# Moving the value transposes of a gated recurrence into the projection stream, and re-spacing the two streams

### What is the reference?

```python
def hgrn2_mixer(h, lower_bound, w_in, gnorm_w, w_out):
    proj = h @ w_in
    q, f, i, z = jnp.split(proj, [...], axis=-1)        # 8 heads, keys and values of 128
    q = jax.nn.silu(q)
    log_f = jnp.logaddexp(jnp.log(lb), jnp.log1p(-lb) + jax.nn.log_sigmoid(f))
    k = -jnp.expm1(log_f)
    o = chunked_gated_recurrence(q, k, v=i, log_f)
    o = o * lax.rsqrt(jnp.mean(o * o, axis=-1, keepdims=True) + NORM_EPS) * gnorm_w
    return (o * jax.nn.silu(z)) @ w_out
# with, for each head and token:  S = S * exp(log_f) + k^T v ;  o = q S
```

### What was edited?

The transposes of the values (`vt`) and ScalarE's copy of them leave the back and become the last call of the front; their PSUM bank is now taken from the front's ring. On every engine the numbers of empty calls change, and the declared counts go from 32 and 28 to 36 and 23. The arithmetic is the same.

```diff
-    Fpe = k.steps("front_products", "q", "z", "f", "v")
-    Fa = k.steps("front_scalar", "thq", "thz", "thf", "lg", "v", "dx")
+    Fpe = k.steps("front_products", "q", "z", "f", "v", "vt")
+    Fa = k.steps("front_scalar", "thq", "thz", "thf", "lg", "v", "dx", "vt")
...
-            merge((front(u + 1) if u + 1 < UN else None, 32), (back(u), 28))
+            merge((front(u + 1) if u + 1 < UN else None, 36), (back(u), 23))
 # TensorE, front
             yield from project(1, "f", u)
-            yield
+            for _ in range(4):
+                yield
             yield from project(2, "v", u)
+            yield
+            b, before = fb.take("vt", u)
+            pe.wait_ge(*Fa.by("v", u))
+            if before is not None:
+                pe.wait_ge(*taken_front(*before))
+            for j in range(4):
+                sl = slice(j * P, (j + 1) * P)
+                ins = pe.transpose(b[:, sl], th(u, 2)[:, sl], k.c("ident"))
+            ins.then_inc(*Fpe.did("vt"))
             yield
 # TensorE, back: the same block is removed after "diag"; then, from "kt" on
             ins.then_inc(*Bpe.did("kt"))
-            for _ in range(4):
-                yield
+            yield
+            yield
             b, before = kb.take("ds", u)
             pe.wait_ge(*Bv.by("kt", u))
-            pe.wait_ge(*Ba.by("vt", u))
+            pe.wait_ge(*Fa.by("vt", u))
...
             ins.then_inc(*Bpe.did("ds"))
-            for _ in range(3):
-                yield
+            yield
             b, before = kb.take("o", u)
 # ScalarE, front
-            yield
+            for _ in range(4):
+                yield
             yield from project("v", u)
...
             act(a, e0_at, e0_at, ACT.Exp).then_inc(*Fa.did("dx"))
             yield
+            a.wait_ge(*Fpe.by("vt", u))
+            act(a, v_at[u % 2], fb.at("vt", u), ACT.Copy).then_inc(*Fa.did("vt"))
+            yield
 # ScalarE, back: one yield and the copy of "vt" are removed; ahead of the square
-            for _ in range(9):
+            for _ in range(5):
                 yield
 # GpSimd: the same 4 yields ahead of "v", one more behind the differences; back: one less, and 12 -> 8
 # VectorE, front, between the scan and the halves of level 0
-            for _ in range(5):
+            yield
+            for _ in range(7):
                 yield
             v.wait_ge(*Fa.by("dx", u))
             v.wait_ge(*Fv.by("k", u))
             halves(u, 0, e0_at, e0_at, Fv, "e1", "e2")
             yield
+            yield
 # VectorE, back: one yield less after "diag"
             v.tensor_copy(kt_at, kb.at("kt", u)).then_inc(*Bv.did("kt"))
-            for _ in range(4):
-                yield
+            yield
+            yield
             bs = kb.at("ds", u)
...
-            for _ in range(7):
+            for _ in range(5):
                 yield
             v.wait_ge(*Ba.by("rs", u))
```

More of the change, by code:

```diff
@@ L1054, in recurrence @@
     set_a = k.steps("bounds_exp", "l0", "l1")
-    Fpe = k.steps("front_products", "q", "z", "f", "v")
-    Fa = k.steps("front_scalar", "thq", "thz", "thf", "lg", "v", "dx")
+    Fpe = k.steps("front_products", "q", "z", "f", "v", "vt")
+    Fa = k.steps("front_scalar", "thq", "thz", "thf", "lg", "v", "dx", "vt")
     Fv = k.steps("front_vector", "q", "z", "k", "b", "e1", "e2")
     Fp = k.steps("front_pool", "d")
-    Bpe = k.steps("back_products", "diag", "vt", *(f"l{l}" for l in range(LEVELS)), "kt", "ds", "o", "norm")
-    Ba = k.steps("back_scalar", "dx1", "dx2", "vt", *(f"dx{l}" for l in range(3, 7)), "eb", "dk", "sq", "ln", "rs")
+    Bpe = k.steps("back_products", "diag", *(f"l{l}" for l in range(LEVELS)), "kt", "ds", "o", "norm")
+    Ba = k.steps("back_scalar", *(f"dx{l}" for l in range(1, 6)), "dx6", "eb", "dk", "sq", "ln", "rs")
     Bv = k.steps("back_vector", "e1_1", "e2_1", "diag", *(x for l in range(5) for x in (f"e1_{l + 2}", f"e2_{l + 2}", f"s{l}")),
@@ L1065, in taken_front @@
     def taken_front(kind, u):
-        at = {"q": (Fv, "q"), "z": (Fv, "z"), "f": (Fa, "thf"), "v": (Fa, "v")}
+        at = {"q": (Fv, "q"), "z": (Fv, "z"), "f": (Fa, "thf"), "v": (Fa, "v"), "vt": (Fa, "vt")}
         s, name = at[kind]
@@ L1070, in taken_back @@
     def taken_back(kind, u):
-        at = {"diag": (Bv, "diag"), "vt": (Ba, "vt"), "kt": (Bv, "kt"), "ds": (Bv, "st3"), "o": (Bv, "on"), "norm": (Ba, "ln")}
+        at = {"diag": (Bv, "diag"), "kt": (Bv, "kt"), "ds": (Bv, "st3"), "o": (Bv, "on"), "norm": (Ba, "ln")}
         s, name = at[kind] if kind in at else (Bv, kind)
@@ L1127, in front @@
             yield from project(1, "f", u)
+            for _ in range(4):
+                yield
+            yield from project(2, "v", u)
             yield
-            yield from project(2, "v", u)
+            b, before = fb.take("vt", u)
[6 more added lines that the diff above has]
+            ins.then_inc(*Fpe.did("vt"))
             yield
@@ L1276, in front @@
             if u:
-                a.wait_ge(*Bpe.by("vt", u - 1))
+                a.wait_ge(*Fpe.by("vt", u - 1))
             k.tanh(th(u, 1), fb.at("z", u), scale=0.5).then_inc(*Fa.did("thz"))
@@ L1309, in back @@
                     yield
-                    if l == 0:
-                        a.wait_ge(*Bpe.by("vt", u))
-                        act(a, v_at[u % 2], kb.at("vt", u), ACT.Copy).then_inc(*Ba.did("vt"))
                 elif l + 2 == LEVELS:
@@ L1398, in back @@
                 yield
-            for _ in range(12):
+            for _ in range(8):
                 yield
```

### What does the profiler show before the change?

How to read it: one execution, slowest core, us unless ns; L and a number is a source line. 1 busy time by engine, 2 the same in 40 slices (tenths; PEclk the granted TensorE clock), 3 DMA queues, 4 the chain that set the end, 5 groups by cost and what they waited for, 6 DMA issues and landing times.

```text
span 4035.6 us, 78395 instructions
## 1 busy us (share of the span) xinstructions
PE 3672.4 (91%) x32928; PEld 2778.9 (69%) x32928; DVE 2030.2 (50%) x4568; ACT 1589.1 (39%) x2978; POOL 1124.2 (28%) x1214
## 2 busy tenths in 40 slices
PE   7999979898899998999997979999999996888889
PEld 4555547686677776777775857777776774777777
DVE  4655652344555556555554435655666664233222
ACT  2444441222444444444443334444444443344332
POOL 0000001131444443444442323222222320333232
PEclk9999989899999999999998989999999998999999
DMA  3000000222111010101102331111111113222132
GB/s 121 27 1 1 1 11 21 73 84 97 31 32 32 27 37 22 38 27 32 32 22 79 128 126 45 38 41 41 39 39 39 39 29 121 63 63 63 43 115 88
DMA packets 220093, 202.64 MB, mean 50 GB/s; under 512 B 7072, under 2 KB 191840, under 8 KB 219744
## 3 DMA queue, kind: packets, MB, share of 16 engines
q1 hardware_dynamic: 219744, 197.62, 15.6%
HBM read 164.04 MB, written 33.55 MB: 49 GB/s over the span
## 4 chain that ended last, share of the span: by engine, by line
PE 71%; DVE 9%; issue 6%; ACT 5%; POOL 5%; DMA 3%; SPq 1%; DVEq 0%; POOLq 0%; ACTq 0%
PE bank L193 17%; PE bank L195 15%; PE bank L194 15%; PE bank L447 4%; PE bank L1173 2%; POOL arena_cut L1345 2%; ACT arena L187 2%; PE bank L2232 2%; DMA arena<-in_rec_w_in 2%; DVE arena L685 2%; PE bank L2243 1%; PE bank L487 1%; ACT arena_cut L187 1%; ACT arena L188 1%; PE bank L311 1%
## 5 line engine op out<-in xcount | busy, mean ns | idle before, releaser
L194 PE MATMUL bank<-hT_cut,arena_cut 128*128 128x512 f32 x2080 | 835.1, 401 | 0.0
L193 PE MATMUL bank<-hT_cut,arena_cut 128*128 128x512 f32 x1112 | 518.8, 467 | 41.5 <-POOL arena_cut L1868 27.9
L187 ACT ACTIVATE arena<-bank 128x512 f32<-128x512 f32 (+1 forms) x584 | 311.7, 570 | 607.6 <-PE bank L195 461.8
L187 ACT ACTIVATE arena<-arena 128x512 f32<-128x512 f32 (+3 forms) x690 | 361.3, 550 | 294.1 <-POOL arena L1357 208.3
L194 PEld LDWEIGHTS bank<-hT_cut,arena_cut 128*128 128x128 f32 x2080 | 404.4, 194 | 79.9 <-issue 19.3
L195 PE MATMUL bank<-hT_cut,arena_cut 128*128 128x512 f32 x1112 | 446.7, 402 | 0.0
L193 PE MATMUL bank<-arena_cut,hT_cut 128*128 128x512 f32 (+1 forms) x960 | 363.3, 378 | 61.0 <-POOL oT_cut L949 61.0
L188 ACT ACTIVATE arena<-arena 128x256 f32<-128x256 f32 (+2 forms) x336 | 210.1, 626 | 511.8 <-DVE arena L177 276.7
L193 PE MATMUL bank<-oT_cut,arena_cut 128*128 128x512 f32 x712 | 322.9, 453 | 55.8 <-DVE hT_cut L1413 23.3
L194 PE MATMUL bank<-arena_cut,hT_cut 128*128 128x512 f32 (+1 forms) x960 | 359.2, 374 | 0.0
L2501 POOL TENSOR_TENSOR arena_cut<-arena,arena_cut 128x256 fp32r<-128x256 f32 x272 | 224.0, 854 | 477.5 <-ACT arena_cut L187 477.5
(11 more groups left out here) (237 smaller groups left out, 7064.4 us busy)
## 6 DMA issues: line engine op xcount, KB each, us to landing
arena<-in_w_in SPq DMA_DIRECT2D x100, 512.0 KB, 3.8
arena<-in_rec_w_in SPq DMA_DIRECT2D x64, 512.0 KB, 4.0
x_after<-arena SPq DMA_DIRECT2D x32, 512.0 KB, 2.6
arena<-x_after SPq DMA_DIRECT2D x32, 512.0 KB, 4.2
oT<-in_x SPq DMA_DIRECT2D x16, 512.0 KB, 3.4
arena<-in_x SPq DMA_DIRECT2D x16, 512.0 KB, 3.5
h_after<-hT SPq DMA_DIRECT2D x4, 2048.0 KB, 7.7
hT<-h_after SPq DMA_DIRECT2D x4, 2048.0 KB, 16.7
```

What stands on the lines that cost most here:

```text
L187: return e.activation(out, a, f, bias=bias, scale=scale)
L193: pe.matmul(out, a[0], b[0], start=start, stop=False)
L194: pe.matmul(out, a[0], b[1], start=False, stop=False)
```

### What were the times without the change?

| | before |
|---|---|
| median of 3 runs | 4036.9 us (4034.14 to 4038.19) |
| the profiled execution | 4036.9 us, span 4035.6 us |
| TensorE (PE) busy | 3672.4 us, 91% |
| VectorE (DVE), ScalarE (ACT), GpSimd (POOL) busy | 50%, 39%, 28% |
| granted TensorE clock, mean | 0.956 |
| recurrence stage, 1050 to 2150 us | PE busy 1047.0 of 1100 us |

### What was expected?

The prediction took TensorE to set the recurrence's time; 80 us added less 58 us removed made the kernel about 20 us slower, 4056 us, with a range of 4012 to 4095 us.

### Faster or slower?

New time over old: 1.0069, so slower.

| | before | after |
|---|---|---|
| median | 4037.15 us | 4064.22 us |
| ratio, 95% interval | | 1.0069 [1.0052, 1.0087] |
| the profiled execution | 4036.9 us | 4071.8 us |
| span of the profiled execution | 4035.6 us | 4070.5 us |
| first to last diagonal product of the recurrence | 1087.8 us | 1117.2 us |

The kernel became 27 us slower. The stage accounts for it: in the two traces the recurrence is 29.4 us longer, from the starts of its first and last diagonal products. As a whole the two traces differ by 34.9 us, as the execution profiled after lies 7.6 us above its median; the other 5.5 us fall ahead of that stretch and behind it.

A forecast was written before the change was run, and what follows sets the result against it.

The forecast's parts named there:

- the state products: Recurrence, TensorE: key transposes and state products become neighbours, so VectorE's 0.69 us copy leaves about 1.0 us idle per merged unit.
- the value transposes: Recurrence, TensorE: they follow the value product at once and wait for ScalarE's 0.60 us copy, about 0.85 us idle.
- The gain: Recurrence, odd units: the rounding no longer waits for the normalization, so the first score product's wait goes, about 58 us gained.
- the wait of the score product: Recurrence, TensorE: first score product after a front waits 40.7 us in all, up to 2.4 us each; this should go.
- the clock's part: Recurrence: clock lost to the odd units' waits, about 20 us over the stage, to be regained.
- one stretch at 0.83: Recurrence: 10 us at clock 0.83 lose 1.7 us, extended over a dozen odd units to estimate the clock loss.
- The loss: Recurrence, TensorE: three products follow their inputs too closely, 2.6 us in each of 31 merged units, some 80 us.
- the wait for the states: Recurrence: VectorE runs the scan ahead of the state updates, so TensorE wants the first state some 0.75 us too early.
- gaps of under one microsecond cost little clock: Recurrence, TensorE: gaps of one microsecond may cost little clock, since 1.84 us idle in one stretch left it at 1.00.

### Why was the prediction right in sign and size, and which terms were off?

The forecast was 4056 us, 20 us slower than before, with the range 4012 to 4095; the time is 4064 us, 27 us slower.

**The main cause.** In the recurrence TensorE sets the time, and the change put three of its products directly behind what they depend on: the state products behind VectorE's copy of the transposed keys, the output products behind state updates that now follow the scan, and the value transposes behind ScalarE's copy of the value product. TensorE idles 0.78, 0.3 to 0.5 and 0.75 us there, in nearly every merged unit (the front of one unit issued among the back of the one before). A unit takes 35.6 us where an undisturbed one took 32.8 to 33.0. Shown by undoing it: with TensorE's three empty calls moved from ahead of the value product to behind it, and nothing else, the changed kernel takes 3999.8 us (beside runs of the kernel before at 4040.6 us). That is 0.9898 of the time before instead of 1.0069, about 69 us. This moved all three gaps at once; the gap of the transposes alone was worth 29 us (4040.1 us with the transposes two chunks later), that of the states 22 us (4047.3 us with the updates ahead of the scan). The gap ahead of the state products was not tried alone. What the two leave of the whole loss of 79 us is some 28 us; from the starts of the products, 1.13 us in each of 31 units, it is estimated at 35 us, and the two agree within the spread of the runs.

**The gain, as predicted in kind.** The prediction said that every second unit waits because the rounding of the next weights stands behind the normalization, and that the new order frees it. It does: with only that order changed in the kernel before, the wait of the score product is gone from all merged units (40.7 us in all became 6.2 us, in the last unit alone) and the time fell by 51 us, to 3989.3 us. In the changed kernel the wait is gone from the merged units in the same way. So, if the order is worth as much there, the change holds a gain of about 51 us and a loss of about 79 us (from 0.9872 to 1.0069 of the time before).

**The gain was sized a little too high.** It was put at 58 us, from 40.7 us of waiting and some 20 us for the clock, which add up to 61. The waiting units before show what the clock took. Of fourteen, six took 35.9 us at a granted clock of 1.00, seven took 37.0 us at 0.95, and one took 38.3 us at 0.91 (1.00 is 2.4 GHz throughout; a lower mean has part of the unit at 1.2 GHz). So the clock's part is 7 times 1.1 and once 2.4 us, about 10 us. The step that failed is reading one stretch at 0.83 as the rule for a dozen units, at 1.7 us each: eight units of fourteen lost clock, most of them 1.1 us. The other 41 us of the gain are the fourteen units' way from 35.9 to 33.0 us.

**The loss was close in sum, with one part too high and one left out.** It was put at 2.6 us a unit, 80 us in 31 units: 1.0 us for the state products, 0.75 for the wait for the states, 0.85 for the value transposes. Read from start to start and beside the kernel before, the state products come 1.03 us late (1.38 us behind the key transposes, where the next product used to follow them by 0.35), the output products 0.51 us in 23 units and 0.67 us in eight, and the value transposes 0.90 us. So the wait for the states was put 0.1 to 0.25 us too high. The part left out is that these products also hold TensorE longer in their new places. The next product starts 0.91 us after the state products instead of 0.81, 0.24 us after the output pair instead of 0.14, and 0.41 us after the value transposes instead of 0.35, about 0.26 us together. Only for the output pair is that shown to be the gap's: with the updates ahead of the scan it is 0.14 us again. The transposes keep their 0.41 us where they follow the normalization product without a wait. In sum a unit loses 2.7 to 2.9 us. That the two errors nearly cancel is luck.

The idle times in the trace are shorter than these delays, as a product is drawn beyond the moment at which the next one can start: the key transposes are drawn 0.60 us long. The Trainium skill's "Perfetto Trace Analysis", section "Tensor Engine Instruction (MATMUL, LD_WEIGHTS)", says that TensorE's reported end is an estimate from the instruction's size and not an observation; the trace agrees in so far as the value matmuls are drawn 0.39 us long while they start 0.23 us apart.

**The clock after.** That gaps of under one microsecond cost little clock held: in each of the 26 units of the changed kernel away from the middle and the ends of the stage, with three such gaps each, the granted clock is 1.00.

### What carries over to other kernels?

Where one engine sets the time and streams are merged by counting calls, look for each round trip (product, copy on another engine, next product) and put as much independent work between its ends as the copy takes; here two or three chunks (three matmuls of the projections, 0.69 us together) hide a copy of 0.6 to 0.7 us, as no wait was left behind either. An empty call in one stream gives no distance to the products of the other: the three that were put into the front ahead of the value product left the key transposes and the state products of the back neighbours, and moved behind it they left three chunks between them. Before a block is moved to cure a wait, ask which instruction stands ahead of the late one on its own engine: one empty call on each of two engines gave all of the gain without the move.

### What did the runs show of the hardware that was not expected?

A gap of 2.43 us in TensorE's stream lowered the granted clock in some units and not in others, with the same instructions around it. Of the fourteen units with it in the kernel before, six took 35.9 us at 1.00, seven 37.0 us at 0.95, and one 38.3 us at 0.91. Of two stretches of 10 us with such a gap one was granted 1.00 and the other 0.83. What tells the two apart was not tried. Three gaps of 0.3 to 0.8 us in a unit of 35.6 us left the clock at 1.00.

A gap can also cost more than its length. The output pair held TensorE for 0.24 us, from its start to that of the next product, behind a gap of 0.3 to 0.5 us and for 0.14 us without one. The score product took 0.58 to 0.59 us at full clock behind its gap of 2.43 us as without one. Why the two differ was not tried.
